# Tile 0's square sums taken one gate chunk earlier, and the sample's first inverse built by GpSimd

**Trace summary.** How to read it: one execution, slowest core, us unless ns; L and a number is a source line. 1 busy time by engine, 2 the same in 40 slices (tenths; PEclk the granted TensorE clock), 3 DMA queues, 4 the chain that set the end, 5 groups by cost and what they waited for, 6 DMA issues and landing times. The chain is left out here.

```text
span 1476.4 us, 21155 instructions
## 1 busy us (share of the span) xinstructions
PE 1437.6 (97%) x8144; PEld 1143.3 (77%) x8144; DVE 973.3 (66%) x1765; ACT 625.8 (42%) x963; POOL 356.8 (24%) x236
## 2 busy tenths in 40 slices
PE   8999999998999999999899999999999999999986
PEld 6999999987998898788767667667667667767732
DVE  6648877515667676046978767767767767767628
ACT  3565333414244423011125555555555565565400
POOL 0000000004234340002463333333333333334200
PEclk9999999979999999999999999999999999999999
DMA  6222222210000002800739999999999999999767
GB/s 226 72 72 86 86 85 85 86 32 16 1 2 2 30 1 83 328 29 5 285 122 382 365 374 375 372 369 368 375 375 363 366 364 366 374 367 364 264 254 319
DMA packets 55932, 313.32 MB, mean 212 GB/s; under 512 B 15200, under 2 KB 16224, under 8 KB 36640
## 3 DMA queue, kind: packets, MB, share of 16 engines
q1 hardware_dynamic: 36080, 276.19, 49.5%
q0 software_dynamic: 19760, 35.89, 6.5%
HBM read 301.37 MB, written 42.12 MB: 233 GB/s over the span
## 5 line engine op out<-in xcount | busy, mean ns | idle before, releaser
L393 PE MATMUL bank<-x_hi,w_hi 128*128 128x274 f32 x768 | 230.4, 300 | 0.0
L2294 POOL DMA_INDIRECT expert_rows<-lru,slot_ids x64 | 155.9, 2435 | 297.8 <-DVE lru L2515 286.2
L395 PE MATMUL bank<-x_hi,w_lo 128*128 128x274 f32 x768 | 225.4, 294 | 0.0
L394 PE MATMUL bank<-x_lo,w_hi 128*128 128x274 f32 x768 | 224.5, 292 | 0.0
L2508 DVE TENSOR_TENSOR gate_up_lo<-wide,gate_up_hi 128x2048 fp32r<-128x2048 f32 x84 | 192.1, 2287 | 40.4 <-ACT gate_up_hi L2448 40.4
L2373 PE MATMUL bank<-gate_up_hi,rows_hi 128*128 128x512 f32 x512 | 206.3, 403 | 0.0
L2374 PE MATMUL bank<-gate_up_lo,rows_hi 128*128 128x512 f32 x512 | 200.3, 391 | 0.0
L2375 PE MATMUL bank<-gate_up_hi,rows_lo 128*128 128x512 f32 x512 | 200.0, 391 | 0.0
L2448 ACT ACTIVATE gate_up_hi<-wide 128x2048 fp32r<-128x2048 f32 x84 | 161.1, 1919 | 0.0
L394 PEld LDWEIGHTS bank<-x_lo,w_hi 128*128 128x128 f32 x768 | 147.7, 192 | 0.3
L393 PEld LDWEIGHTS bank<-x_hi,w_hi 128*128 128x128 f32 x768 | 146.9, 191 | 1.1 <-DVE w_lo L603 0.5
(11 more groups left out here) (358 smaller groups left out, 2583.0 us busy)
## 6 DMA issues: line engine op xcount, KB each, us to landing
wide<-in_w_exp SPq DMA_DIRECT2D x43, 2048.0 KB, 15.0
kept_wide<-in_w_exp SPq DMA_DIRECT2D x21, 2048.0 KB, 14.8
w_out_first<-in_w_in SPq DMA_DIRECT2D x48, 512.0 KB, 3.5
wide<-in_w_exp SPq DMA_DIRECT2D x22, 1024.0 KB, 13.1
w_out_first<-in_w_exp SPq DMA_DIRECT2D x21, 1024.0 KB, 13.4
kept_rows<-in_w_exp SPq DMA_DIRECT2D x21, 1024.0 KB, 13.3
expert_rows<-expert_rows SPq DMA_DIRECT2D x5, 1536.0 KB, 21.5
wide<-in_w_out SPq DMA_DIRECT2D x5, 1024.0 KB, 10.0
```

The source lines that it names most:

```text
L393: nc.tensor.matmul(out, wh[:, k, :], x_hi[:, k, at], start=(k == 0), stop=False)
L394: nc.tensor.matmul(out, wh[:, k, :], x_lo[:, k, at], start=False, stop=False)
L395: last = nc.tensor.matmul(out, wl[:, k, :], x_hi[:, k, at], start=False, stop=(k == DC - 1))
L2294: return pool.indirect_dma_start(out=dram["expert_rows"], out_offset=bass.IndirectOffsetOnAxis(ap=index, axis=0), in_=source, in_offset=No ...
```

**Old kernel.**

| what | before |
|---|---|
| median of 3 runs | 1479.24 us (1478.94 to 1480.58) |
| profiled execution | 1478.25 us, span 1476.4 us |
| PE / DVE / ACT / POOL busy | 97% / 66% / 42% / 24% of the span |
| granted clock of PE, 294 to 300 us and 300 to 306 us (chunk 43) | 1.00, 1.00 |
| the same, 312.5 to 330.4 us (chunk 45) | 0.50 |
| the same, 330.4 to 333 us | 0.55 |
| the same, 333 to 339 us | 1.00 |
| the same, 360 to 370 us (first joins) | 0.84 |

**Reference program.**

```python
proj = x @ w_in
qkv_raw, z, b_raw, a_raw, lx, ly = jnp.split(proj, [V_END, Z_END, B_END, A_END, LX_END], axis=-1)
qkv, gdn_buf_new = causal_dwconv(qkv_raw, gdn_buf, gdn_conv_w)
qkv = jax.nn.silu(qkv.astype(f32))
q, k, v = jnp.split(qkv, [GDN_DIM, 2 * GDN_DIM], axis=-1)
q = l2norm(q.reshape(bsz, T, GDN_HEADS, GDN_DK)) * (GDN_DK ** -0.5)
k = l2norm(k.reshape(bsz, T, GDN_HEADS, GDN_DK))
...
def l2norm(t):
    return t * lax.rsqrt(jnp.sum(t * t, -1, keepdims=True) + 1e-6)
...
# inside gdn_chunked
lower = jnp.where(strict, jnp.einsum('bhnid,bhnjd->bhnij', k_beta, k) * decay, 0.0)
m = lower + jnp.eye(chunk, dtype=lower.dtype)
sol = lax.linalg.triangular_solve(m, rhs, left_side=True, lower=True, unit_diagonal=True)
```

**Patch.** Tile 0's sums go from gate chunk 43 to chunk 42, and VectorE reads them behind the split at n = 43 instead of n = 44. The sample's first inverse, identity minus the first joined blocks, is built by GpSimd between tile 0's mask of level 2 and the sample's mask of level 2, instead of by VectorE behind the first join. A new semaphore tells TensorE and VectorE that it is there.

```diff
             for j in range(8):
-                project(pe, 40 + j, j, between={3: sum_prompt, 5: sum_sample}.get(j))
+                project(pe, 40 + j, j, between={2: sum_prompt, 5: sum_sample}.get(j))
...
-                elif n == 44:
+                elif n == 43:
                     rf.read(dve, 0)
...
                     if level:
                         pe.wait_ge(s_x_few, level)
+                        pe.wait_ge(s_xb_few, 1)
...
                     for level in range(2, 6):
                         scale_masks(t, level)
+                        if level == 2:
+                            pool.wait_ge(s_p_few, 1)
+                            pool.tensor_tensor(x_inv_few[0:DEC], eye_few, joined_few[0:DEC], ALU.subtract)\
+                                .then_inc(s_xb_few, 1)
                         if level < levels_few:
                             scale_masks_few(level)
...
                     dve.wait_ge(s_pa_few, level + 1)
+                    if level == 1:
+                        dve.wait_ge(s_xb_few, 1)
                     nc.vector.tensor_tensor(joined_few[0:DEC], few(6, 0), row_mask_few[level % 2][0:DEC], ALU.mult)\
                         .then_inc(s_p_few, 1)
-                    if not level:
-                        dve.wait_ge(s_p_few, 1)
-                        nc.vector.tensor_tensor(x_inv_few[0:DEC], eye_few, joined_few[0:DEC], ALU.subtract)
```

More of the change, by code:

```diff
@@ L806, in delta_rule_stage @@
         s_on, s_ot, s_otr = sem("o_normed"), sem("o_transposed"), sem("o_gated")
-        s_few_decay = sem("sample_decay_scaled")
+        s_xb_few, s_few_decay = sem("sample_inverse_begun"), sem("sample_decay_scaled")
         s_mask_few, s_pa_few, s_p_few, s_px_few, s_x_few = (
```

**Outcome.** Faster: a run takes 0.98% less time than it did.

| what | before | after |
|---|---|---|
| median | 1479.74 us (4 runs, 1478.94 to 1480.58) | 1465.22 us (4 runs, 1464.13 to 1466.31) |
| ratio | | 0.9902, 95% interval [0.9885, 0.9919] |
| profiled execution: time, span | 1478.25, 1476.4 us | 1464.3, 1462.5 us |
| mean granted clock | 0.988 | 0.995 |

A forecast was written before the change was run, and what follows sets the result against it. TensorE was taken to bound the gate chunks, and to take turns with VectorE in the delta rule stage. Gains of 12.6 us and 4 us, together 16.6 us, gave 1462.6 us, range 1460 to 1468 us.

The forecast's parts named there:

- 12.6 us in the gate chunks: Gate chunks, TensorE's path: 2.9 us from the hole, 8.7 us from chunk 45's sums, 1 us from the half-speed rest.
- 4 us in the delta rule stage: Sample's first inverse moved to GpSimd: 3.1 us, and up to 1.4 us from TensorE's clock; 4 us taken.
- The hole, not the sums, brought the clock down: Chunk 45: TensorE's wait for the read halved its clock, since chunk 43 ran as many sums at full clock without a hole.
- the sums at full clock: Chunk 45, first to last sum: 17.7 us becomes 9.0 us at chunk 43's 0.60 us a sum, 8.7 us less.
- The two slower or weaker cases: Clock falls in chunk 45 anyway: about 7 us remain, 1472 us; chunk 42's sums lower it through chunk 45: 1491 us.

**Why the prediction was right, and which term was mis-sized.**

The forecast was 1462.6 us, in a range of 1460 to 1468 us; measured were 1465.22 us, 14.5 us below the kernel before where 16.6 were forecast: 12.6 us in the gate chunks and 4 us in the delta rule stage.

**The main cause is TensorE's clock, which fell to half behind a wait of 2.7 us.** In the kernel before, the sample's first one-column sum in gate chunk 45 waited for VectorE's read of tile 0's sums out of the shared bank, and that read stood in VectorE's queue behind the splitting of the weights for chunk 46 into their high and low parts. The wait cost 2.7 us itself, and behind it the granted clock stood at 0.50 for 20 us, so the chunk took 20.8 us. With that read alone put one chunk's split sooner the clock stayed at 1.00, the chunk took 11.3 us and the kernel 1467.97 us against 1478.92 us. That is 10.9 us of the 14.5.

**The move of tile 0's sums is worth nothing.** The prediction put the end of the wait down to the read, which the change moves one split sooner, and gave the move of the sums no gain of its own. With the sums alone put into chunk 42, the kernel took 1478.80 us against 1478.92 us: the read still came behind ScalarE's and VectorE's split for chunk 46, and it was that order, not the sums' end, that TensorE waited for.

**The hole, not the sums, brought the clock down, as predicted, but the sums made it stay down.** The prediction inferred the first from chunk 43, where as many sums ran at full clock without a wait; what kept the clock down for 20 us it did not say. With the same 2.69 us hole in chunk 45 and the sample's sums in chunk 46, the clock fell as before and was back after 3.3 us of plain matmuls; with the sums right behind the hole it stayed down 20 us. That kernel took 1473.85 us against 1479.57 us. Sums without a hole ran at a clock of 1.00. So the slow sums of the kernel before, one every 1.18 us, from which the prediction took most of its gain, came of the two together: chunks 45 and 46 took 28.35 us with the hole before the sums, 21.9 us with the hole before plain matmuls, and 17.8 us without the hole.

**The mis-sized term is the sums at full clock.** The prediction took the 0.60 us at which tile 0's sums followed each other, and with it 9.0 us from the sample's first sum to its last. They took 10.94 us, 0.73 us each, so 17.7 us fell by 6.8 us and not by 8.7. With tile 0's squares (128 columns of weights) loaded in place of the sample's (32 columns), the spacing was 0.60 us and the chunk took 9.42 us instead of 11.32 us. So the row of another shape was the wrong one to carry over: it makes 1.9 of the 2.1 us by which 12.6 us became 10.5 us, and by which the forecast was too low. The Trainium skill, "TensorEngine Tiling (Array Packing)", section "Key Properties", says that a change of the tiling mode drains TensorE; each of the sample's sums stands between matmuls with 128 columns of weights, and the traces here agree in so far as a sum costs 0.13 us more when its own weights have 32 columns. That a drain is what takes this time, no run here shows.

**The second part held: 4 us forecast, 4.0 us measured alone.** The prediction said that the sample's first inverse held VectorE for 3.14 us and TensorE for 2.44 us behind it, that GpSimd had slack for it, and that TensorE's clock would give back up to 1.4 us more. With that operation alone given to GpSimd the kernel took 1474.91 us against 1478.92 us. In the trace of the changed kernel the joins of levels 1 and 3 came 4.4 us closer together: 3.1 us of VectorE, and the rest from TensorE, whose products behind the hole no longer ran at half clock (16 of them took 2.03 us at a granted clock of 1.00, instead of 3.46 us at 0.53). GpSimd took 0.72 us for it, where the prediction had the 0.60 us of a like operation, and it lay in slack, as predicted.

**Why VectorE's operation took 3.14 us was not said in the prediction.** Read as the operation's own cost, the 3.14 us gave the right gain all the same. With the operation left on VectorE and GpSimd's mask of level 3 held back until later, it took 0.71 us, and the kernel 1475.08 us against 1478.92 us, nearly the whole gain of this part. So it had no work of 3 us in it; it stood still while GpSimd made masks. The Trainium skill, "SBUF — State Buffer", section "Who interferes with whom", says that a VectorE instruction with two SBUF inputs contends with a GpSimd instruction that reads SBUF. The traces here agree for this one (identity and joined blocks, both in SBUF): VectorE's operation of the same 32 by 256 elements just before it, beside the same first mask but with one input from PSUM, took 0.40 us.

**The two slower or weaker cases did not come.** The clock did not fall in chunk 45 without the hole, which would have left 1472 us, nor at tile 0's sums in chunk 42, which could have given 1491 us: the granted clock was 1.00 in both.

What stays open: whether the one columns or the narrow weights of the sample's sums kept the clock down behind the hole, as no run separates the two; why VectorE's operation got in at the first gap between two masks when a later mask was held back, and only after the third mask in the kernel before; and some 0.5 us between the joins and the end in the profiled execution.

**What to carry to other kernels.**

Read the granted clock behind each hole of TensorE, not only the hole: here 2.7 us of waiting cost 10.5 us, because one-column matmuls stood between the others behind it; the same wait before plain matmuls cost 4.1 us in the same two chunks. Where two groups share a bank, look at the place of the read in the reading engine's own queue first; the read one split sooner was the whole gain of the gate chunks, and the earlier sums did nothing. A VectorE operation far longer than others of its shape calls for a look at what GpSimd does in that time; here holding GpSimd back gained 3.8 us, and moving the operation 4.0 us.

**What the runs showed of the hardware that was not expected.**

- Behind a hole of 2.69 us TensorE's granted clock went from 1.00 to 0.50 (2.4 to 1.2 GHz). It came back after 3.3 us when only 274-column matmuls followed, but stayed down 20 us where a pair of one-column matmuls stood between every three of them. The same mix without a hole ran at 1.00.
- At full clock, one-column matmuls with 32 columns of weights between matmuls with 128 columns came 0.73 us apart, and such matmuls with 128 columns 0.60 us, though the record of a pair is shorter with the 32 columns (0.22 us against 0.28 us).
- A VectorE operation of 32 by 256 elements on two SBUF operands took 3.14 us across three of GpSimd's masks, and 0.71 us with the third of them held back.
